# A hybrid encoder layer on eight cores: second weight chunk in halves, squares at other units, late down chunks by columns, last half chunk in plain fp32

### What is the reference?

```python
h = rmsnorm(x, norm1_g)                       # x: (1, 512, 2048), all fp32
u = h @ w_in                                  # 2048 -> 5120
a_out = silu(layernorm(dwconv31(glu(u[..., :2048]))))
b_out = dilated_attention(u[..., 2048:])      # 8 heads of 128
x = x + concat([a_out, b_out]) @ w_out        # 2048 -> 2048
h2 = rmsnorm(x, norm2_g)
g, v = split(dwconv3(h2 @ w_up))              # 2048 -> 2 x 5632
x = x + (silu(g) * v) @ w_down                # 5632 -> 2048
```

### Which lines change?

The second chunk is fetched in two halves, with the last of the first four pairs of token tiles between them. The squares of the tokens and their sums are put at other units. The twelve late down chunks go in `LATE_ORDER`, pairs of (group, column), and the hidden tile gets a third buffer. Columns 0 to 2 are summed where they end. The chunk before the last is fetched in halves, the last one in three pieces; the second half of the last one is multiplied unsplit, in plain fp32, into a bank that also takes the residual rows and the sum of the two halves of column 3.

```diff
+LATE_ORDER = ((0, 0), (1, 0), (0, 1), (1, 1), (2, 0), (2, 1), (0, 2), (1, 2), (2, 2), (0, 3), (1, 3), (2, 3))
...
+HALVED = range(CHUNKS - 1 - 1, CHUNKS - 1)
...
-    for g in range(GROUPS - LATE_DOWN, GROUPS):
-        plan += [("down", g, g, n) for n in range(OUT_COLS)]
+    late = range(GROUPS - LATE_DOWN, GROUPS)
+    plan += [("down", late[k], late[k], n) for k, n in LATE_ORDER]
...
+        hid_third, _ = place("hidden_parts_third", [P, KC, 2 * ROWS], F32R, o)
...
-        X_SPLIT = (None, None, None, None, 3, 3, 8, 9)
-        X_SQUARE = {2: (0, 1), 8: (2,), 9: (3,)}
-        SQUARED = (0, 1, 4, 5, 6, 2, 7, 3)
-        X_ADD, X_STATS = {8: (1, 4), 9: (5, 6), 12: (2,), 14: (7, 3)}, 16
+        X_SPLIT = (None, None, None, None, 4, 4, 8, 9)
+        X_SQUARE = {4: (0, 1), 10: (2,), 11: (3,)}
+        SQUARED = (4, 5, 0, 1, 6, 7, 2, 3)
+        X_ADD, X_STATS = {5: (1, 4, 5), 11: (6, 7), 12: (2,), 14: (3,)}, 16
...
-        UP_TURN = [(gate + 2, value + 2) for gate, value in UP_END]
+        UP_TURN = [(gate + 2, value + (1 if g == GROUPS - 1 else 2)) for g, (gate, value) in enumerate(UP_END)]
...
-        HID_HIGH = [max(gated + 3, 2 * down_end(g - 2) if g >= 2 else 0) for g, gated in enumerate(GATED)]
-        HID_LOW = [high + 1 for high in HID_HIGH]
+        HID_HIGH = [max(gated + (1 if g == GROUPS - 1 else 3), 2 * down_end(g - 3) if g >= 3 else 0) for g, gated in enumerate(GATED)]
+        HID_LOW = [high + (0 if g == GROUPS - 1 else 1) for g, high in enumerate(HID_HIGH)]
...
+                elif c in HALVED:
+                    sp.dma_start(raw(c)[:, 0:HALF], w[kg, n][:, 0:HALF]).then_inc(half_in[c], 16)
+                    sp.dma_start(raw(c)[:, HALF:], w[kg, n][:, HALF:]).then_inc(w_arrived[slot], 16)
+                elif c == 1:
+                    sp.dma_start(raw(c)[:, 0:HALF], w[kg, n][:, 0:HALF]).then_inc(second_in, 16)
+                    fetch_x(3)
+                    sp.dma_start(raw(c)[:, HALF:], w[kg, n][:, HALF:]).then_inc(w_arrived[slot], 16)
                 elif c == CHUNKS - 1:
-                    sp.dma_start(raw(c)[:, 0:HALF], w[kg, n][:, 0:HALF]).then_inc(last_in, 16)
-                    sp.dma_start(raw(c)[:, HALF:], w[kg, n][:, HALF:]).then_inc(w_arrived[slot], 16)
+                    for arrived, at in ((last_in, slice(0, HALF)), (late_in, slice(HALF, HALF + NCOL)),
+                                        (w_arrived[slot], slice(HALF + NCOL, 2 * HALF))):
+                        sp.dma_start(raw(c)[:, at], w[kg, n][:, at]).then_inc(arrived, 16)
...
-            for pairs, chunks in (((2, 3), (1, 2, 3)), ((4, 5), (4,)), ((6, 7), ())):
+            for pairs, chunks in (((2,), (1, 2, 3)), ((4, 5), (4,)), ((6, 7), ())):
...
-            x_high(2)
-            x_high(3)
             for u in range(2, LEAD):
+                x_high(u)
                 split_high(u)
...
+            def last_residual():
+                pe.wait_ge(up_ready, 2 * GROUPS)
+                mm(last_sum, con[0:QROWS, K_ID + 1:K_ID + 1 + ROWS], res[0:QROWS, D - NCOL:D], start=True, stop=False)
+
+            def last_tile(t):
+                pe.wait_ge(late_in if t == KC // 2 else w_arrived[slots[CHUNKS - 1][0]],
+                           16 if t == KC // 2 else arrivals(CHUNKS - 1))
+                return mm(last_sum, gated[:, ROWS * t:ROWS * (t + 1)], raw(CHUNKS - 1)[:, NCOL * t:NCOL * (t + 1)],
+                          start=False, stop=False)
...
+                    if u == UNITS - 1:
+                        last_tile(KC - 1)
+                        continue
+                    if u == UNITS - 2:
+                        last_tile(KC // 2)
...
-            for n in (OUT_COLS - 2, OUT_COLS - 1):
-                down_sum(n)
+                if u in DOWN_SUM:
+                    down_sum(DOWN_SUM.index(u))
+                if u == DOWN_SUM[1] + 2:
+                    last_residual()
+            pe.wait_ge(down_ready, OUT_COLS)
+            mm(last_sum, con[:, K_SUM + 1:K_SUM + 1 + ROWS], down_rows[:, 1, :], start=False, stop=True
+               ).then_inc(last_summed, 1)
```

More of the change, by code:

```diff
@@ L82, in down_end, with columns_end @@
         return value_end(g + 1) + 1
-    return value_end(GROUPS - 1) + OUT_COLS * (g - GROUPS + LATE_DOWN + 1)
+    return value_end(GROUPS - 1) + LATE_DOWN * OUT_COLS
+def columns_end(n):
+    return value_end(GROUPS - 1) + LATE_ORDER.index((LATE_DOWN - 1, n)) + 1
 CHUNKS = down_end(GROUPS - 1)
 UNITS = 2 * CHUNKS
+HALVED = range(CHUNKS - 1 - 1, CHUNKS - 1)
 LEAD = 4
@@ L275, in hybrid_encoder_layer @@
         assert e <= ffn_first + slot_bytes
-        hid, e = place("hidden_parts", [P, 2, KC, 2 * ROWS], F32R, ffn_second)
+        hid_pair, e = place("hidden_parts", [P, 2, KC, 2 * ROWS], F32R, ffn_second)
         up_mid, e = place("up_middle_tap", [P, 2, KC * ROWS], F32, e)
@@ L309, in hybrid_encoder_layer @@
         ident = con[:, K_ID:K_ID + P]
+        last_sum = side[0:ROWS, 1, :]
+        hid = (hid_pair[:, 0], hid_pair[:, 1], hid_third)
         def param(c):
@@ L344, in hybrid_encoder_layer @@
         x_in = [sem(f"x_in{k}") for k in range(DT // 2)]
-        first_in = sem("first_in")
-        last_in, tables_ready, zeros_ready = (sem(n) for n in ("last_in", "tables_ready", "zeros_ready"))
+        first_in, second_in = sem("first_in"), sem("second_in")
+        half_in = {c: sem(f"half_in{c}") for c in HALVED}
+        last_in, late_in, tables_ready, zeros_ready = (sem(n) for n in ("last_in", "late_in", "tables_ready", "zeros_ready"))
         w_arrived = [sem(f"w_arrived{k}") for k in range(SLOTS)]
@@ L378, in hybrid_encoder_layer @@
             "down_ready", "down_summed", "out_ready", "out_written"))
+        last_summed, last_out_ready = sem("last_summed"), sem("last_out_ready")
         def arrivals(c):
@@ L412, in hybrid_encoder_layer @@
         UP_END = [(2 * gate_chunk(g) + 8, 2 * value_end(g)) for g in range(GROUPS)]
-        UP_TURN = [(gate + 2, value + 2) for gate, value in UP_END]
+        UP_TURN = [(gate + 2, value + (1 if g == GROUPS - 1 else 2)) for g, (gate, value) in enumerate(UP_END)]
         UP_TAPS = [[[turned + t // (part + 1) for t in range(KC)] for part, turned in enumerate(UP_TURN[g])]
                    for g in range(GROUPS)]
-        UP_LAST_TAP = [[taps[-1] + 1 for taps in UP_TAPS[g]] for g in range(GROUPS)]
+        UP_LAST_TAP = [[taps[-1] + (0 if g == GROUPS - 1 and part else 1) for part, taps in enumerate(UP_TAPS[g])]
+                       for g in range(GROUPS)]
         GATE_ACT = [last[0] + 3 for last in UP_LAST_TAP]
         GATED = [last[1] for last in UP_LAST_TAP]
-        HID_HIGH = [max(gated + 3, 2 * down_end(g - 2) if g >= 2 else 0) for g, gated in enumerate(GATED)]
-        HID_LOW = [high + 1 for high in HID_HIGH]
-        DOWN_END = [2 * (down_end(GROUPS - 2) + n + 1) for n in range(OUT_COLS - 1)]
+        HID_HIGH = [max(gated + (1 if g == GROUPS - 1 else 3), 2 * down_end(g - 3) if g >= 3 else 0) for g, gated in enumerate(GATED)]
+        HID_LOW = [high + (0 if g == GROUPS - 1 else 1) for g, high in enumerate(HID_HIGH)]
+        DOWN_OUT = [2 * columns_end(n) - 2 for n in range(OUT_COLS - 1)]
+        DOWN_SUM = [2 * columns_end(n) for n in range(OUT_COLS - 1)]
         def token_scale(blk):
@@ L490, in _ @@
                     sp.dma_start(res[0:QROWS, :], x_rows).then_inc(res_in, 16)
-            for n in range(OUT_COLS):
+            for n in range(OUT_COLS - 1):
                 sp.wait_ge(out_ready, n + 1)
@@ L494, in _ @@
                              ).then_inc(out_written, 16)
+            sp.wait_ge(last_out_ready, 1)
+            sp.dma_start(out[:, NCOL * (OUT_COLS - 1):D], down_rows[0:ROWS, 0, :]).then_inc(out_written, 16)
             sp.wait_ge(out_written, 16 * OUT_COLS)
@@ L504, in split_high @@
             def split_high(u):
-                if u >= UNITS:
+                if u >= UNITS - 1:
                     return
@@ L510, in split_high @@
                     act.wait_ge(last_in, 16)
-                elif half == 0 or c == CHUNKS - 1:
+                elif u == 2:
+                    act.wait_ge(second_in, 16)
+                elif half == 0 and c in HALVED:
+                    act.wait_ge(half_in[c], 16)
+                elif half == 0 or c == 1 or c in HALVED:
                     act.wait_ge(w_arrived[slots[c][0]], arrivals(c))
@@ L617, in down_out @@
             def down_out(n):
-                act.wait_ge(unit_done, 2 * (down_end(GROUPS - 2) + n + 1))
+                act.wait_ge(unit_done, 2 * columns_end(n) - (n == OUT_COLS - 1))
                 if n >= 2:
@@ L647, in _ @@
                             up_out(g, part, u)
-                if u in DOWN_END:
-                    down_out(DOWN_END.index(u))
+                if u in DOWN_OUT:
+                    down_out(DOWN_OUT.index(u))
                 for pair, at in enumerate(X_SPLIT):
@@ L761, in _ @@
                         act.wait_ge(hidden_ready, g + 1)
-                        if g >= 2:
```

(31 more changed lines are left out.)

### Where does the old version spend its time?

How to read it: one execution, slowest core, us unless ns; L and a number is a source line. 1 busy time by engine, 2 the same in 40 slices (tenths; PEclk the granted TensorE clock), 3 DMA queues, 4 the chain that set the end, 5 groups by cost and what they waited for, 6 DMA issues and landing times.

```text
span 706.5 us, 8470 instructions; the slowest of 8 cores (700.9 to 706.5 us)
## 1 busy us (share of the span) xinstructions
PE 672.8 (95%) x3008; PEld 453.8 (64%) x3008; DVE 587.5 (83%) x850; ACT 554.1 (78%) x878; POOL 0.2 (0%) x4
## 2 busy tenths in 40 slices
PE   9998999999999999999989999999999888889887
PEld 5776777777778887655556666566665545445543
DVE  3668679998977655689989999999998888888986
ACT  4863958888777555679999999999997878778874
POOL 0000000000000000000000000000000000000000
PEclk9999999999999999999999999999999999999999
DMA  8995675555744699999999999999999999999993
GB/s 231 323 325 186 221 247 187 173 186 182 228 138 169 210 329 321 312 332 335 346 348 335 341 332 346 342 338 336 341 344 343 339 334 340 342 339 330 346 337 110
DMA packets 29383, 203.91 MB, mean 289 GB/s; under 512 B 3419, under 2 KB 3419, under 8 KB 5467
## 3 DMA queue, kind: packets, MB, share of 16 engines
q1 hardware_dynamic: 29341, 203.37, 85.7%
HBM read 202.83 MB, written 0.52 MB: 288 GB/s over the span
## 4 chain that ended last, share of the span: by engine, by line
PE 45%; DMA 28%; DVE 17%; ACT 6%; issue 2%; SPq 1%; ACTq 0%; DVEq 0%
DMA w_raw<-w_up_dram 19%; DVE w_low L789 13%; PE acc L1096 9%; PE acc L1098 8%; PE acc L1097 8%; DMA w_raw<-w_in_dram 5%; DMA w_raw<-w_down_dram 5%; PE side L1096 4%; PE side L1098 4%; PE side L1097 4%; ACT w_high L502 4%; PE acc L1323 2%; DVE up_conv L935 1%; ACT up_conv L502 1%; ACT up_middle_tap L502 1%
## 5 line engine op out<-in xcount | busy, mean ns | idle before, releaser
L789 DVE TENSOR_TENSOR w_low<-w_raw,w_high 128x1024 fp32r<-128x1024 f32 x374 | 439.7, 1219 | 83.8 <-ACT w_high L502 81.5
L502 ACT ACTIVATE w_high<-w_raw 128x1024 fp32r<-128x1024 f32 (+1 forms) x378 | 383.8, 1056 | 91.7 <-PE acc L1098 37.8
L1096 PE MATMUL side<-w_high,h_high 128*66 128x512 f32 (+1 forms) x448 | 178.5, 398 | 10.2 <-DVE w_low L789 10.1
L1097 PE MATMUL side<-w_low,h_high 128*66 128x512 f32 (+1 forms) x448 | 176.2, 393 | 0.0
L1098 PE MATMUL side<-w_high,h_low 128*66 128x512 f32 (+1 forms) x448 | 175.9, 393 | 0.0
L1096 PEld LDWEIGHTS side<-w_high,h_high 128*66 128x66 f32 (+1 forms) x448 | 62.7, 140 | 59.7 <-DVE w_low L789 25.1
L1096 PE MATMUL acc<-w_high,h_high 128*128 128x512 f32 x240 | 95.0, 396 | 3.3 <-DVE w_low L789 3.3
L1098 PE MATMUL acc<-w_high,h_low 128*128 128x512 f32 x240 | 94.3, 393 | 0.0
L1097 PE MATMUL acc<-w_low,h_high 128*128 128x512 f32 x240 | 94.2, 393 | 0.0
L1098 PEld LDWEIGHTS side<-w_high,h_low 128*66 128x66 f32 (+1 forms) x448 | 62.7, 140 | 40.9
L1323 PE MATMUL acc<-w_high,hidden_parts 128*128 128x512 f32 x176 | 73.8, 420 | 12.3 <-DVE w_low L789 12.2
(11 more groups left out here) (144 smaller groups left out, 506.6 us busy)
## 6 DMA issues: line engine op xcount, KB each, us to landing
w_raw<-w_up_dram SPq DMA_DIRECT2D x88, 1024.0 KB, 28.4
w_raw<-w_down_dram SPq DMA_DIRECT2D x43, 1024.0 KB, 31.8
w_raw<-w_in_dram SPq DMA_DIRECT2D x39, 1024.0 KB, 6.6
w_raw<-w_out_dram SPq DMA_DIRECT2D x16, 1024.0 KB, 11.3
x_first<-x_t_dram SPq DMA_DIRECT2D x4, 512.0 KB, 10.5
x_raw<-x_t_dram SPq DMA_DIRECT2D x4, 512.0 KB, 21.3
w_raw<-w_in_dram SPq DMA_DIRECT2D x2, 512.0 KB, 9.2
w_raw<-w_down_dram SPq DMA_DIRECT2D x2, 512.0 KB, 30.6
```

Of the source, the lines that this page charges most:

```text
L502: return nc.scalar.activation(*args, **kwargs)
L789: v.tensor_tensor(w_low[:, u % SPLITS, :], raw(u // 2)[:, HALF * half:HALF * (half + 1)], w_high[:, u % SPLITS, :].bitcast(F32), ALU.subtr ...
L1096: mm(bank, high(j), wh, start=first and j == 0, stop=False)
L1097: mm(bank, high(j), wl, start=False, stop=False)
```

### How fast was the old version?

| what | before |
|---|---|
| median of 3 runs | 709.42 us (708.22 to 709.55) |
| the profiled execution, its own time | 708.29 us |
| its span on core 7, the slowest | 706.5 us (cores: 700.9 to 706.5) |
| TensorE matmuls busy | 672.8 us (95%) |
| VectorE busy | 587.5 us (83%) |
| ScalarE busy | 554.1 us (78%) |
| DMA moved, mean rate | 203.91 MB, 289 GB/s |
| low part of a unit, L789, VectorE | mean 1219 ns, x374 |
| high part of a unit, L502, ScalarE | mean 1056 ns, x378 |

### What was predicted before the run?

TensorE was taken to set the pace up to 240 us, the DMA engines from there to the last chunk. Front 4.3 us plus end 2.8 us made 7.1 us off 709.4, so 702.3 us, within 699.0 to 706.5.

### Did it help?

The edit hardly moved the run time (-0.41%).

The changed kernel takes 705.67 us (median of 5 runs) beside 709.42 us for the kernel before; the ratio is 0.9959, with a 95% interval of 0.9939 to 0.9979. That is 2.9 us (1.5 to 4.3) off by the ratio and 3.75 us by the medians. The forecast was 7.1 us off.

What follows compares the result with a forecast made beforehand.

Steps and rivals of the forecast that it cites:

- the front: Start of the kernel, where TensorE sets the pace up to 240 us: 1.3 + 2.0 + 1.0 = 4.3 us saved.
- The half transfer: At the start: halving brings the first unit of chunk 1 a megabyte earlier, removing TensorE's gap before it, 1.3 us.
- the first stop of TensorE: TensorE's wait of 1.34 us before chunk 1 for VectorE's low part, claimed to go.
- The second stop of 1.97 us: TensorE's wait at 58.39 us for VectorE's low part; goes as three sums run in VectorE's idle time, 2.0 us.
- The low clock after it: Granted clock of 0.78 over 5 us after the stop at 58.39 us; some 1.1 us return, summed as 1.0.
- the DMA stretch: From 240 us to the last chunk, DMA share 1.00, about 340 GB/s; time saved at the front should move it.
- The end is worth 2.8 us: After the last transfer, awaited until 693.36 us, 13.1 us of work follow; changes there save 2.8 us.
- two splits of 1.06 and 1.22 us: At the end: the last half chunk loses these two splits, counted as saved time.
- a half of the chunk before: At the end: the chunk before the last can begin about 1.5 us earlier as a half.
- two plain matmuls and a longer sum: At the end: two plain matmuls and a longer last sum give some 2 us back.
- three columns that finish earlier: At the end: three columns finish before the last data are in; no size given.
- Against it: Strongest counter-case: chunk 4 splits delayed, DMA stretch no earlier, last chunks await hidden tile; about 711 us; slower: chance 0.05.

### Why was the forecast too large?

The kernel before was timed at 709.42 us and the changed one at 705.67 us, ratio 0.9959; the forecast was 702.3 us, 7.1 us off. The direction was right, the size was not: the measured gain is 2.9 us by the ratio. In what follows the front is judged by the first gated product of the convolution branch, an instruction that VectorE of every core reaches some 85 us into the kernel, and times of instructions are means of the eight cores unless a core is named; chunk 1 is the second weight chunk. **The main cause of the gain is that sums of squares left a crowded stretch of VectorE**: three of them moved into a stretch in which it had been idle (5.65 us on core 7). With that move alone the first gated product came at 81.5 us instead of 84.9 us. Two kernels that both fetch chunk 1 whole and both have the new end, and differ in that move alone, took 707.8 and 704.4 us, ratios 0.9993 and 0.9931 to the kernel before (708.3 us in their series): some 4.4 us. **The main cause of the missing part is that fetching chunk 1 in halves made the transfers behind it late**: with chunk 1 whole and in its old place, and squares, sums and end as changed, the kernel took 704.4 us, ratio 0.9931, 4.9 us off instead of 2.9. Of the 4.2 us missing these are 2.0; the rest is an end worth 1.1 us instead of 2.8, and some 0.8 us that stay open.

Point by point:

- *The half transfer brings the first unit of chunk 1 a megabyte earlier and the first stop of TensorE goes, 1.3 us.* This step failed. The first stop did go, on all cores, but ScalarE could start on the half only 1.5 us earlier than on the whole (17.9 against 19.3 us), the second half came 1.5 us later than it had and chunk 2 came 2.7 us later, and the DMA engines moved 266 GB/s between 10 and 20 us where they had moved 309. ScalarE then waited for chunk 5 until 45.0 us, not until 42.3, and TensorE stopped for VectorE's low parts behind it (at 52 and 55 us on core 4). With the chunk whole again, the first gated product came 1.8 us earlier, at 81.3 us, although the first stop was back on six cores. With the chunk whole and moved between token pairs 2 and 3, so that only the halving was undone, the queue moved 305 GB/s, chunk 5 was awaited until 42.2 us, TensorE did not stop on any core from 12 to 72 us, and the kernel took 704.2 us, ratio 0.9935. The forecast had counted the bytes ahead of the first unit and held the rate of the queue fixed. The Trainium skill, page "SBUF — State Buffer", section "The DMA setup-cost knee", says that a nearly fixed cost sits on every transfer, so that larger ones run at a higher rate; the rates above agree with it in direction, but no run here tells that cost from the smaller packets.
- *The second stop of 1.97 us goes, since three sums of squares now run in VectorE's idle time.* The mechanism was right. With the squares and sums moved and nothing else, neither this stop nor the one that many cores have some 3.6 us ahead of it was left, and the first gated product came 3.4 us earlier. In the changed kernel as a whole, with its late chunks, five of the eight cores have a stop of about 1.5 us at this place again, and seven have one of 0.5 to 1.2 us some 3 us ahead of it or in its place.
- *The low clock after it, 0.78 over 5 us, comes back with it, 1.0 us (1.1 us by these two numbers).* It did, but it was a term of single cores. Of the eight cores of the kernel before, two showed it (core 7, the slowest, at 60 us; core 4). With the end alone changed and the old stop in place, five of eight showed it; with any kernel without that stop, none. Instead, the kernels that reach 220 us early have a low clock there on some cores: three of eight after the change, none before. It costs those cores some 1.6 us, and 0.6 us in the mean.
- *The front is 4.3 us in all and passes through the DMA stretch to the end.* It was 1.7 us at the first gated product and 1.2 us at the first residual addition. With chunk 1 whole between token pairs 2 and 3 it was 4.1 us at the first gated product (80.7 against 84.9 us), so the sum missed mainly by what the halves cost. The passing was right, although a weight buffer is set free by VectorE's second low part, some units ahead of TensorE, and not by TensorE itself: with the front alone changed the kernel took 706.5 us, ratio 0.9961. There, 1.2 us at the first residual addition were 1.5 us at the end of the span.
- *The end is worth 2.8 us: two splits of 1.06 and 1.22 us go, a half of the chunk before can begin 1.5 us earlier, two plain matmuls and a longer sum give 2 us back.* This term was mis-sized too, and it did not add up: the terms with a price make 1.8 us, and the other 1.0 us rested on three columns that finish earlier, which had none. With the end alone changed the ratio was 0.9993 (0.9978 to 1.0008), and the end's own stretch, from the tenth hidden tile on, was 1.2 us shorter. The two splits were not what the end waited for: with the last half split again, that stretch stayed within 0.3 us. From the last wait for a transfer the changed kernel's chain is 11.8 us, of which TensorE has 8.8 (the sum of its seven pieces from 693.18 to 702.02 us); each of the two plain matmuls costs it 1.00 us there, where the four products of a whole unit cost 0.9 to 1.2. The wait that ended at 693.36 us in the kernel before was not for the last transfer, as the forecast took it, but for the chunk before the last. In the changed kernel the half of that chunk could not help: on the slowest core the last transfer waited for, until 690.81 us, was the chunk ahead of it, and 14.5 us of the span were still to come, where it had been 13.1 us. Which part of the new end gives its 1.2 us is not shown.
- *Against it: the moved squares delay ScalarE's splits of chunk 4, TensorE stops there instead, and the time is about 711 us.* It did not happen. With the squares alone moved, no core had a stop over 0.15 us between 24 and 62 us.

Taken together, the stages of the changed kernel give 1.2 us from the front and 1.1 us from the end (51.2 us against 52.4 from the tenth hidden tile on), 2.3 us, within the measured 1.5 to 4.3. The mean span shrank by 1.4 us: some 0.8 us are lost between the sixth and the tenth hidden tile (135.3 us against 134.5), and no run here says to what.

### What carries over to other kernels?

Before halving a transfer to feed the first unit sooner, look at what queues behind it: on a queue that was busy all the time the half gained 1.5 us for one unit, and the second half and the next chunks, up to the fourth behind it, came 1.5 to 2.7 us later. Where an engine stops another by side work, move the side work into a stretch in which that engine waits for something else; this was worth more than the whole change as it was built. Count a split as gain at the end only if the chain from the last landing runs through it; if TensorE runs without a gap there, only fewer products help.

### What did the runs show of the hardware that was not expected?

Halving one 1 MB transfer at the start lowered the rate between 10 and 20 us from 305 to 266 GB/s in the mean of the cores, between two kernels that differ in the halving alone, with the DMA engines busy all the time in both.

The granted clock fell without any stop of TensorE. In the changed kernel with chunk 1 whole, core 5, around 225 us (stretch, length, busy us of PE, PEld, DVE, ACT, POOL, then granted clock, DMA share, GB/s):

```profile
222.00:224.00 2.00, 2.00 (x21) 2.00 (x19) 1.69 (x6) 1.34 (x4) 0.00 (x0) 1.00 0.00 0
224.00:226.00 2.00, 2.00 (x11) 1.76 (x11) 1.93 (x5) 1.43 (x5) 0.00 (x0) 0.81 0.00 0
226.00:228.00 2.00, 2.00 (x6) 1.52 (x6) 1.90 (x4) 0.00 (x0) 0.00 (x0) 0.50 0.80 266
228.00:230.00 2.00, 2.00 (x9) 1.62 (x8) 1.59 (x7) 0.20 (x1) 0.00 (x0) 0.84 0.61 258
```

TensorE was busy for all of every stretch, and yet the clock went from 1.00 to 0.50, which is 1.2 GHz, and began to come back. From 221.8 to 224.5 us, just ahead of the fall, it ran 24 small matmuls of 66 columns, with a weight load for each; cores that kept their clock ran the same ones. This was seen on one to five of the eight cores of each kernel whose first gated product came at 83.1 us or earlier in the mean of the cores; the kernel before and the ones with the front alone and the end alone, all later, had it on none of their 24 cores. An early core alone is not enough: with the front alone changed, core 4 had its first gated product at 80.6 us and kept its clock. What sets it off is open.
